# Rotary halves read across partitions, squares folded by VectorE, combine products moved ahead of a turning

## The diff under test

Rotary: the projected halves are no longer copied by ScalarE and exchanged by a TensorE product with a matrix `swap`; VectorE reads them from PSUM, each half of the partitions from the other half. The sign lies in the sine table. The work moves from chunk steps 7 to 10 to steps 4 to 7, and the taps are dealt out anew. Squares: for the layer norm of the convolution and for the norm after the mix VectorE adds blocks of squares before TensorE sums columns. Combine: products 2 and 3 go before the second turning, 4 and 5 one chunk earlier or at the same one.

```diff
-TAP_STEPS = [4] * 2 + [12] * 3 + [8] * 4 + [8] * 6
+TAP_STEPS = [4] * 2 + [8] * 4 + [9] * 4 + [8] * 6
...
-        SCATTER_AFTER = {5: (0, 1), 8: (2, 3), 9: (4, 5), 10: (6,), 11: (7,)}
+        SCATTER_AFTER = {5: (0, 1), 7: (2, 3), 8: (4,), 9: (5,), 10: (6,), 11: (7,)}
...
# TensorE
-                    if CH_K <= c < CH_K + 4:
-                        i = c - CH_K
-                        pe.wait_ge(s["qk_raw"], l * 4 + i + 1)
-                        mm(M[i][:], swap, qk[:, i * 512:(i + 1) * 512], start=True, stop=True).then_inc(s["swapped"], 1)
...
                     if c == 19:
-                        pe.wait_ge(s["ln_squares"], l + 1)
-                        column_sum(M[1][:, 0:S], tmp, CB).then_inc(s["ln_var"], 1)
-                    if CH_MIX < c <= CH_MIX + 3:
-                        norm_sum(M[2][:, 0:S], l * 3 + 1, (c - CH_MIX - 1,) if c < CH_MIX + 3 else (2, 3))
+                        pe.wait_ge(s["ln_folded"], l + 1)
+                        column_sum(M[1][:, 0:S], tmp, 2).then_inc(s["ln_var"], 1)
+                    if c == CH_MIX + 3:
+                        pe.wait_ge(s["mix_squares_added"], l * 2 + 2)
+                        for k in (0, 1):
+                            mm(M[2][:, 0:S], ones, tmp[:, k * S:(k + 1) * S], start=k == 0, stop=False)
+                        pe.wait_ge(s["squares"], (l * 3 + 1) * 4 + 4)
+                        for k in (6, 7):
+                            m = mm(M[2][:, 0:S], ones, tmp[:, k * S:(k + 1) * S], start=False, stop=k == 7)
+                        m.then_inc(s["norm_sum"], 1)
...
# ScalarE
-            activate(sin[:], gates[:, 256:512], ACT.Sin)
+            activate(sin[0:P // 2], gates[0:P // 2, 256:512], ACT.Sin, scale=-1.0)
+            activate(sin[P // 2:P], gates[P // 2:P, 256:512], ACT.Sin)
...
-                    if CH_Q <= u < CH_V:
-                        i = u - CH_Q
-                        if i == 0:
-                            act.wait_ge(s["part_split"], l * PIECES + H_MEMN + 2)
-                        copy(qk[:, i * 512:(i + 1) * 512], src[:]).then_inc(s["qk_raw"], 1)
-                        act.wait_ge(s["qk_raw"], l * 4 + i + 1)
-                        act.sem_inc(free, 1)
...
# VectorE
+                def add_mix_squares(i):
+                    dve.wait_ge(s["squares"], (l * 3 + 1) * 4 + i + 1)
+                    ve.tensor_tensor(tmp[:, 0:512], tmp[:, 0:512], tmp[:, i * 512:(i + 1) * 512], ALU.add
+                                     ).then_inc(s["mix_squares_added"], 1)
+                    dve.wait_ge(s["mix_squares_added"], l * 2 + i)
...
-                    if 7 <= u <= 10:
-                        i = u - 7
-                        dve.wait_ge(s["sin_done"], 1)
-                        dve.wait_ge(s["swapped"], l * 4 + i + 1)
+                    if CH_Q <= u < CH_V:
+                        i = u - CH_Q
+                        if i == 0:
+                            dve.wait_ge(s["sin_done"], 1)
+                        raw_heads = job(JOB[u])[:].rearrange("p (h t) -> p h t", h=2)
                         x = qk[:, i * 512:(i + 1) * 512].rearrange("p (h t) -> p h t", h=2)
                         y = tmp[:, i * 512:(i + 1) * 512].rearrange("p (h t) -> p h t", h=2)
-                        two = [P, 2, S]
-                        ve.tensor_tensor(y, M[i][:].rearrange("p (h t) -> p h t", h=2), sin[:].unsqueeze(1).broadcast_to(two),
-                                         ALU.mult)
-                        link(ve.tensor_tensor(x, x, cos[:].unsqueeze(1).broadcast_to(two), ALU.mult))
+                        for mine, other in ((slice(0, P // 2), slice(P // 2, P)), (slice(P // 2, P), slice(0, P // 2))):
+                            ve.tensor_tensor(y[mine], raw_heads[other], sin[mine].unsqueeze(1).broadcast_to([P // 2, 2, S]), ALU.mult)
+                        ve.tensor_tensor(x, raw_heads, cos[:].unsqueeze(1).broadcast_to([P, 2, S]), ALU.mult
+                                         ).then_inc(bank_free[JOB[u] % RB], 1)
+                        freed(dve, l, JOB[u])
                         ve.tensor_tensor(x, x, y, ALU.add).then_inc(s["rotated"], 1)
...
                         ve.tensor_tensor(r[:], r[:], sg[:], ALU.mult).then_inc(s["plain_ready"], 1)
+                        dve.wait_ge(s["ln_squares"], l + 1)
+                        ve.tensor_tensor(tmp[:, 0:512], tmp[:, 0:512], tmp[:, 512:1024], ALU.add).then_inc(s["ln_folded"], 1)
...
+                    if CH_MIX + 2 <= u < CH_MIX + 4:
+                        add_mix_squares(u - CH_MIX - 1)
```

More of the change, by code:

```diff
@@ L34 @@
 MAGIC = 12582912.0
-C_ID, C_ONE, C_SWAP, C_BEFORE = 0, 128, 256, 384
-C_BAND = 512
+C_ID, C_ONE, C_BEFORE = 0, 128, 256
+C_BAND = 384
 C_IOTA = C_BAND + 7 * 32
@@ L65 @@
 AX = mybir.AxisListType.X
-DVE_LINKS = 45
+DVE_LINKS = 41
 (CH_CG, CH_CA, CH_Q, CH_K, CH_V, CH_SG, CH_G, CH_RET, CH_CONV, CH_MIX, CH_XQ, CH_XO) = (
@@ L168, in build @@
         GATHER_AFTER = {0: 0, 2: 1, 3: 2, 6: 3}
-        SCATTER_AFTER = {5: (0, 1), 8: (2, 3), 9: (4, 5), 10: (6,), 11: (7,)}
+        SCATTER_AFTER = {5: (0, 1), 7: (2, 3), 8: (4,), 9: (5,), 10: (6,), 11: (7,)}
         ident = const[:, C_ID:C_ID + P]
         ones = const[:, C_ONE:C_ONE + P]
-        swap = const[:, C_SWAP:C_SWAP + P]
         before = const[:, C_BEFORE:C_BEFORE + P]
@@ L180, in build @@
             squares norm_sum norm_root plain_ready part_hi part_split
-            proj_done qk_raw swapped rotated scores masked r_sum r_squares r_norm_sum r_root r_inverse r_factor
-            z_made conv_tap ln_mean ln_centred ln_squares ln_var ln_root ln_scaled
+            proj_done rotated scores masked r_sum r_squares r_norm_sum r_root r_inverse r_factor
+            z_made conv_tap ln_mean ln_centred ln_squares ln_folded ln_var ln_root ln_scaled
             att_scores att_max att_exp att_probs att_T att_pT att_o
-            router_ready scaled squares_added routed route_copied route_turned route_root route_inverse router_sig tok_T tok_hi tok_split chosen ranks sweeps_known count_due
+            router_ready scaled mix_squares_added squares_added routed route_copied route_turned route_root route_inverse router_sig tok_T tok_hi tok_split chosen ranks sweeps_known count_due
             expert_used zeroed onehot_ready gated_link gated_ready gathered xg_ready gate_copied up_copied turned he_silu
@@ L1319, in constants @@
     c[:, C_ONE:C_ONE + P] = 1
-    half = P // 2
-    c[np.arange(half) + half, C_SWAP + np.arange(half)] = -1
-    c[np.arange(half), C_SWAP + half + np.arange(half)] = 1
     c[:, C_BEFORE:C_BEFORE + P] = i[:, None] < i[None, :]
```

## The computation

```python
def _rmsnorm(x, g):
    return x * lax.rsqrt(jnp.mean(x * x, axis=-1, keepdims=True) + EPS) * g

def _rotary(t, positions):
    half = t.shape[-1] // 2                      # 64 of 128
    ...
    t1, t2 = tf[..., :half], tf[..., half:]
    return jnp.concatenate([t1 * cos - t2 * sin, t2 * cos + t1 * sin], axis=-1)

def _conv_module(u, conv_w, conv_b, ln_g, ln_b, w_proj):
    a, g = jnp.split(u, 2, axis=-1)
    z = a * jax.nn.sigmoid(g)
    z = depthwise_conv_31_taps(z, conv_w) + conv_b
    mu = jnp.mean(z, axis=-1, keepdims=True)
    var = jnp.mean(jnp.square(z - mu), axis=-1, keepdims=True)
    z = jax.nn.silu((z - mu) * lax.rsqrt(var + EPS) * ln_g + ln_b)
    return z @ w_proj

for l in range(2):
    h = _rmsnorm(x, norm_mix_g[l]); u = h @ w_in[l]
    q, k = _rotary(...), _rotary(...)
    r = _retention(q, k, v); ...
    x = x + (g_ret * y_ret + g_conv * y_conv) @ w_mix_out[l]
    x = x + _cross_attention(_rmsnorm(x, norm_xattn_g[l]), ...)
    x = x + _grouped_moe(_rmsnorm(x, norm_ffn_g[l]), ...)   # 16 experts, top 2 of 1 group
```

## The kernel as it stood

| what | value |
|---|---|
| median of 3 runs | 1149.47 us (1145.04 to 1152.94) |
| the profiled execution | 1145.33 us, span 1143.5 us |
| TensorE (PE) busy | 1087.7 us, 95% of the span |
| weight loads (PEld) busy | 974.9 us, 85% |
| VectorE (DVE) busy | 969.2 us, 85% |
| ScalarE (ACT) busy | 765.6 us, 67% |
| chain that ended last | PE 82%, ACT 8%, DVE 5%, issue 4%, DMA 1% |
| granted TensorE clock, mean | 0.993 |
| one pair of experts, 357.5 to 392.2 us | PE 33.62, DVE 32.60, ACT 29.55 us busy of 34.70; DMA share 0.97 |

### Profiler output for the unedited kernel

One profiled execution on the slowest core, in us unless ns is written; L12 is line 12 of the kernel. 1 busy time (PEld: TensorE's weight loads), 2 busy tenths in 40 slices (PEclk: granted clock), 3 DMA queues, 4 the chain that ended last, 5 costly groups with the idle time before them and its releaser, 6 DMA issues.

```text
span 1143.5 us, 18459 instructions
## 1 busy us (share of the span) xinstructions
PE 1087.7 (95%) x6932; PEld 974.9 (85%) x6932; DVE 969.2 (85%) x1105; ACT 765.6 (67%) x831; POOL 0.2 (0%) x4
## 2 busy tenths in 40 slices
PE   5999999999999999999899999999999999999996
PEld 5999999988888878888689999999887888877885
DVE  6999977657899999999869997857569999999997
ACT  5544564545898888898644446536468889888885
POOL 0000000000000000000000000000000000000000
PEclk9999999999999999999999999999989999999999
DMA  9654445432999999999725444544339999999990
GB/s 385 229 181 152 152 144 184 148 111 74 335 373 367 368 348 360 358 375 371 305 101 169 173 148 148 170 162 148 111 125 350 362 365 374 368 360 356 358 359 37
DMA packets 40375, 287.76 MB, mean 252 GB/s; under 512 B 4480, under 2 KB 4736, under 8 KB 5632
## 3 DMA queue, kind: packets, MB, share of 16 engines
q1 hardware_dynamic: 40320, 287.00, 67.8%
HBM read 285.93 MB, written 1.05 MB: 251 GB/s over the span
## 4 chain that ended last, share of the span: by engine, by line
PE 82%; ACT 8%; DVE 5%; issue 4%; DMA 1%; SPq 0%; ACTq 0%; DVEq 0%
PE bank L370 10%; PE bank L372 10%; PE bank L371 10%; PE bank L600 9%; PE bank L601 8%; PE bank L579 5%; PE bank L545 5%; PE bank L613 5%; PE bank L614 5%; PE bank L537 5%; ACT whi L654 3%; DVE a_lo L928 1%; DVE tmp L938 1%; ACT L666 1%; PE bank L387 1%
## 5 line engine op out<-in xcount | busy, mean ns | idle before, releaser
L928 DVE TENSOR_TENSOR wlo<-raw,whi 128x2048 fp32r<-128x2048 f32 x268 | 605.2, 2287 | 91.4 <-ACT whi L654 89.5
L654 ACT ACTIVATE whi<-raw 128x2048 fp32r<-128x2048 f32 x268 | 507.6, 1911 | 77.8 <-PE bank L372 37.3
L370 PE MATMUL bank<-a_hi,whi 128*128 128x256 f32 x960 | 276.8, 288 | 6.5 <-DVE a_lo L928 6.3
L372 PE MATMUL bank<-a_hi,wlo 128*128 128x256 f32 x960 | 271.6, 283 | 0.0
L371 PE MATMUL bank<-a_lo,whi 128*128 128x256 f32 x960 | 271.6, 283 | 0.0
L370 PEld LDWEIGHTS bank<-a_hi,whi 128*128 128x128 f32 x960 | 184.0, 192 | 10.8 <-DVE a_lo L928 5.7
L371 PEld LDWEIGHTS bank<-a_lo,whi 128*128 128x128 f32 x960 | 184.1, 192 | 1.2 <-issue 1.0
L372 PEld LDWEIGHTS bank<-a_hi,wlo 128*128 128x128 f32 x960 | 184.0, 192 | 0.0
L613 PE MATMUL bank<-whi,b_lo 128*128 128x512 f32 x256 | 110.8, 433 | 0.0
L600 PE MATMUL bank<-whi,b_hi 128*128 128x512 f32 x256 | 106.5, 416 | 1.8 <-ACT xg_odd L654 1.7
L600 PE MATMUL bank<-whi,xg_odd 128*128 128x512 f32 x256 | 105.9, 414 | 2.2 <-ACT b_hi L654 2.2
(11 more groups left out here) (202 smaller groups left out, 1457.3 us busy)
## 6 DMA issues: line engine op xcount, KB each, us to landing
raw<-experts_in SPq DMA_DIRECT2D x192, 1024.0 KB, 6.7
raw<-dense_in SPq DMA_DIRECT2D x76, 1024.0 KB, 5.1
qk<-mem_in SPq DMA_DIRECT2D x2, 1024.0 KB, 9.3
xT<-x_in SPq DMA_DIRECT2D x1, 1024.0 KB, 4.9
out<-tmp SPq DMA_DIRECT2D x4, 256.0 KB, 2.4
const<-constants_in SPq DMA_DIRECT2D x1, 730.5 KB, 6.2
const<-constants_in SPq DMA_DIRECT2D x1, 512.0 KB, 17.3
vec<-vectors_in SPq DMA_DIRECT2D x1, 282.0 KB, 6.5
```

The lines of the kernel that those rows point to most:

```text
L370: mm(out, hi[:, w], src[0][:, x], start=k == 0, stop=False)
L372: m = mm(out, lo[:, w], src[0][:, x], start=False, stop=k == rows - 1)
L654: return activate(out, src, ACT.Copy)
L928: return ve.tensor_tensor(out, src, hi.bitcast(F32), ALU.subtract)
```

## Forecast, written ahead of the run

The prediction took TensorE, busy 95% of the span, to bound the kernel. Its terms, -12 us (expert loop), +2.5 us (late taps) and -2.4 us (mix norm), summed to -12 us: 1137.5 us, between 1130 and 1146 us.

## Timing with the edit

The kernel needs nearly the same time, 0.32% less.

The changed kernel takes 1147.42 us (median of 11 runs, 1145.99 to 1148.77), the kernel before 1151.8 us (11 runs beside them, 1145.04 to 1152.94): ratio 0.9968, 95% interval 0.9955 to 0.9981. That is 4.4 us faster, under half a per cent; 12 us were forecast.

The account below looks back on a forecast made before the run.

Parts of the forecast that it names:

- the norm after the mix: Norm after the mix: two pairs of column sums fewer, 1.7 us a layer, and last products ending earlier: minus 2.4 us.
- the variance: Convolution layer norm: folded variance sum takes 0.86 us off a layer, but TensorE then only waits longer: no gain.
- the loop term: Expert loop: two combine products fill TensorE's 0.78 us wait before the second turning, over 16 pairs: minus 12 us.
- the dense stage: Stage outside the expert loop: plus 2.5 us for late taps, minus 2.4 us at the norm after the mix.
- the late tap: Convolution taps end near 143.5 us; TensorE waits over 5 us, starting 2.1 us later, second layer 0.4 us: plus 2.5 us.
- the rotary step: Dense stage: each of four pieces gets one more half-partition VectorE product, 0.65 us, 2.6 us a layer.
- The four products a layer: Dense stage: four TensorE exchange products go, 0.86 us each, 3.4 us a layer, not counted as gain.

## Looking back

### Why the prediction was wrong

The forecast was 1137.5 us: 12 us gained in the expert loop, 2.5 us lost to a late last tap of the convolution, 2.4 us gained at the norm after the mix, nothing from the variance, whose squares VectorE now adds. Measured were 1147.42 us against 1151.8 us. The forecast counted from 1149.47 us, a median of three runs, so 2.3 us of the distance lie in the starting point; the other 7.6 us are gain that did not come. Of these the loop term accounts for 3.6 us and the dense stage for 2.8 us, by runs with each part alone; the rest is within the intervals of these runs.

**The main cause of the small gain** is TensorE's wait for the last convolution tap, 5.3 us in each layer, and the slow products behind it. Moving the combine products alone took 1143.09 us, 8.4 us under the kernel before beside it. The dense changes alone took 1154.49 us, 2.9 us over it. And with nothing altered but the taps, dealt out so that none stands behind VectorE's reciprocal, the whole change took 1137.31 us, 10.1 us less: the wait for the taps had gone, and the column sum ran in 1.9 instead of 3.8 us. That this is also the time that was forecast is chance.

**The failed step: the late tap was priced as a wait and nothing else.** The forecast said that TensorE would wait over 5 us, and that the column sum behind the taps would start at 143.5 us in the first layer, 2.1 us late, and 0.4 us late in the second, where idle time of VectorE would absorb the rest. The wait came, 5.3 us twice. In the profiles of the two kernels the sum starts at 144.12 instead of 141.44 us in the first layer, 2.7 us late; in the second it starts 123.2 instead of 121.3 us behind the first product of the layer, 1.9 us late. Together that is 4.6 us instead of 2.5 us. What was left out altogether is what came behind: sum and factors, 3.46 us a layer before, took 6.6 and 5.6 us. That adds 5.3 us. From its first product to the first scores of the cross attention a layer takes 2.9 us more in the changed kernel's profile than before (217.1 and 217.2 instead of 214.2 and 214.3 us), where the forecast had plus 0.1 us for both layers. The measured loss of the dense changes alone, 2.9 us for both, is smaller than these rows: in a second profile of the kernel before, of an execution of 1153.18 us, the first product came 3.0 us later and the sum at 143.1 us, so against it the changed kernel's sum is only 1.0 us late in the first layer.

After 5.3 us without work TensorE's granted clock is 0.55 over the next 6.6 us, and 1.00 before and behind. The Trainium skill, page "TensorE: Matmul & The Clock Gate", section "Part 1: The HAM clock gate (the "warmup" mystery)", says that TensorE's array falls to 1.2 GHz when it has been idle and returns to 2.4 GHz after sustained work. This trace agrees, with these clocks. With 12 products of constants in the wait the clock stayed at 1.00 and the column sum took 1.99 us; the whole kernel gained only 1.7 us by that (1145.72 us). Its trace gains 4.7 us behind the two waits and spends 3.7 us more in the routing. With the taps dealt out earlier, both the wait (10.6 us in the changed kernel) and the slow products behind it (5.3 us) went, but TensorE then waited 4.5 us for the masked scores, with slow products behind that, and lost 6.7 us there. How much of the clock's part alone reaches the total stays open.

**The loop gain was mis-sized: 8.4 us instead of 12 us.** TensorE waited 0.78 us a pair for the copy before the second turning, and filling that with 0.86 us of combine work removed the wait, as forecast. But a pair fell from 34.67 to 34.12 us, so 0.55 us of 0.78 us stayed. In place of the old wait TensorE waits longer for ScalarE's copies of gathered tokens, 0.58 instead of 0.28 us each time: it comes to them sooner, and the copies do not come as much sooner. Behind the loop the wait for the last sum grew by 0.9 us a layer. The final combine behind it took 6.0 instead of 5.4 us in the first layer of that profile; with the tap wait filled it took 5.4 us, so this part differs between executions. VectorE and the transfers kept up, as forecast: VectorE was busy 32.7 us in a pair, the DMA share was 0.96.

**The other terms came out near the forecast.** In the rotary step each piece needs one more VectorE product, as it is split over two halves of the partitions; one such half was put at 0.65 us. VectorE's timeline in the kernel after shows two in 1.39 us, 0.69 us each, as long as the full one:

```profile
52.34 1.39 DVE L1055 TENSOR_TENSOR tmp<-bank,sin 64x512 f32<-64x512 f32 x2
53.74 0.69 DVE L1056 TENSOR_TENSOR qk<-bank,cos 128x512 f32<-128x512 f32 x1
```

From the first product behind the factors to the first scores of the cross attention a layer takes 88.8 instead of 89.9 us, 2.2 us less for both layers, where minus 2.4 us was forecast for norm and variance together. A wait that the forecast did not name is in it: 1.4 us a layer, before the norm, for the squares that VectorE adds. The four products a layer with which TensorE had exchanged the rotary halves did go: from the first product of a layer to the retention scores the first layer takes 75.1 instead of 79.6 us, though part of that is the late start of the first chunk; the second takes 76.3 instead of 79.7 us, the 3.4 us of four products. It was then waited away at the taps, as the forecast had it.

### What to carry to other kernels

Work moved to an engine without idle time is paid at that engine's next deadline, not where it stands: find what the others wait for last (here one tap), add up all that stands ahead of it, and put the owed work first. Then look at the next deadline: with the taps first the masks came late, and 6.7 us of 15.8 us gained were lost there. Price a wait of several microseconds on TensorE with the products behind it at the slower rate, not as idle time alone. And a filled wait is worth less where the next wait on the same path grows: 0.78 us filled gave 0.55 us.

### What the runs showed of the hardware

TensorE's lower clock came after waits of 5.3 us (granted 0.55 over the 6.6 us behind one) and, with the taps dealt out earlier, after one of 2.85 us (a pair of records in 1.17 instead of 0.60 us, granted clock 0.50). In the gathers behind the routing it appeared in one execution of the kernel before and not in another, with only 0.74 us of idle time right ahead of them and TensorE busy 6.41 of the 7.0 us before: 6.6 us at a granted clock of 0.55 against 3.8 us at 1.00 for the same 32 records. What lowers it there is not shown.

A VectorE product on 64 partitions, read from the other half of PSUM, takes as long as one on 128 with the same 512 elements a partition, 0.69 us. The Trainium skill, page "VectorE: DVE Perf Modes", section "The TRN2 errata — SBUF-src ops pay a fixed extra latency per instruction", gives 691 ns for an fp32 addition of two tensors of 512 elements. The changed kernel's trace agrees, with 0.69 us for the addition of the rotary parts (L1059), and shows the same for these half-partition products.
